# A chunked recurrence: diagonal blocks of 16x16 solved on GpSimd instead of 8x8, and keys turned by VectorE and DMAs instead of TensorE

### What is the reference?

```python
def wkv_scan(r, w, k, v, a, b, s0, reverse):
    def step(S, xs):
        r_t, w_t, k_t, v_t, a_t, b_t = xs
        sa = jnp.einsum('bhvk,bhk->bhv', S, a_t)
        S = S * w_t[:, :, None, :] + sa[..., None] * b_t[:, :, None, :] + v_t[..., None] * k_t[:, :, None, :]
        return S, jnp.einsum('bhvk,bhk->bhv', S, r_t)
    xs = tuple(jnp.swapaxes(t, 0, 1) for t in (r, w, k, v, a, b))
    s_T, o = lax.scan(step, s0.astype(jnp.float32), xs, reverse=reverse)
    return jnp.swapaxes(o, 0, 1), s_T
...
    for d, (s0, rev) in enumerate(((s0_f, False), (s0_b, True))):
        ...
        o_d, s_d = wkv_scan(rf.reshape(shp), decay.reshape(shp), k_d.reshape(shp), vf.reshape(shp),
                            -kk, kk * a_h, s0, rev)
```

### What does the change do?

The blocks that GpSimd solves are 16x16, so that 14 columns instead of 6 are eliminated, each by a multiply and an add; there are 80 blocks, one in each partition. The lowest joining level on TensorE is dropped. The `bk` jobs are dropped too: VectorE transposes the scaled keys in 32x32 squares into `flips`, and eight DMAs per unit put the squares in their places in `bktok`, whose layout is now key by chunk. The order of the jobs in `plan` is rewritten, and the masks, scratch shapes and semaphore counts follow.

```diff
-    SB = 8
-    FIRST_LV, LAST_LV = 2, 4
+    SB = 16
+    NBK, STRIDE = 2 * NCK * CK // SB, SB * CK + SB
+    FIRST_LV, LAST_LV = 3, 4
     LEVELS = range(FIRST_LV, LAST_LV + 1)
     STEPS = 2 * (SB - 2)
-    MOVED, ZEROS = 5 * 16, NT * 16
+    MOVED, ZEROS = 6 * 16, NT * 16
...
-        items = [w0, a0, w1, a1, s0, "slot", "scan", sc[0], "slot", sc[1], "slot", sc[2], turn0, "slot", sc[3], turn1, "slot", lv["x", 0, 2], sc[4], "slot", lv["x", 1, 2], "slot", "removal",
-                 lv["d", 0, 2], bk[0], "slot", lv["d", 1, 2], "slot", "exp_in", lv["x", 0, 3], bk[1], "slot", lv["x", 1, 3], "exp_inv", "slot", "pad_b", lv["d", 0, 3], bk[2], "slot", "half0",
-                 lv["d", 1, 3], "exp_ex", "slot", "half1", "pad_k", lv["x", 0, 4], vt[0], "slot", "decay", lv["x", 1, 4], "slot", "far", lv["d", 0, 4], vt[1], "slot", "pad_a", lv["d", 1, 4], "slot", "slot"]
+        items = [w0, a0, w1, a1, s0, "slot", "scan", sc[0], "slot", sc[1], "slot", sc[2], "slot", sc[3], turn0, "slot", sc[4], turn1, "slot", "slot", "removal",
+                 lv["x", 0, 3], "flip0", "slot", lv["x", 1, 3], "slot", "exp_in", "slot", lv["d", 0, 3], "flip1", "slot", "half0", lv["d", 1, 3], "exp_inv", "slot", "half1", "pad_b", "slot",
+                 "exp_ex", lv["x", 0, 4], "slot", "pad_k", lv["x", 1, 4], vt[0], "slot", "decay", "slot", "far", lv["d", 0, 4], vt[1], "slot", "pad_a", lv["d", 1, 4], "slot", "slot"]
...
                 for h in range(2):
-                    sp.dma_start(lb_d[h, 0:CK * NCK * CK].rearrange("(s c t) -> s c t", s=CK, t=CK), sc[HEADS[h], u % NS, :, 0, 0:CK]).then_inc(moved, 16)
+                    dst = lb_d[h].rearrange("(c y) -> c y", c=NCK)[:, 0:CK * CK].rearrange("c (s t) -> s c t", t=CK)
+                    sp.dma_start(dst, sc[HEADS[h], u % NS, :, 0, 0:CK]).then_inc(moved, 16)
                 sp.wait_ge(moved, ZEROS + MOVED * u + 32)
-                src = lb_d.rearrange("h (b x) -> (h b) x", b=SB)[:, 0:SB * NCK * CK].rearrange("g (n t) -> g n t", t=CK)
-                sp.dma_start(blk[:, 0:SB * NCK * SB].rearrange("g (n k) -> g n k", k=SB), src[:, :, 0:SB]).then_inc(moved, 16)
+                src = lb_d.rearrange("h (b y) -> (h b) y", y=STRIDE)[:, 0:SB * CK].rearrange("n (i t) -> n i t", t=CK)
+                sp.dma_start(blk[:, 0:SB * SB].rearrange("n (i k) -> n i k", k=SB), src[:, :, 0:SB]).then_inc(moved, 16)
...
-                sp.dma_start(comp[:].rearrange("p c k -> p (c k)"), tb_d.rearrange("g (i x) -> (g i) x", i=SB)).then_inc(moved, 16)
+                for h in range(2):
+                    src = tb_d[h * NBK // 2:(h + 1) * NBK // 2, :].rearrange("(c b) (i k) -> (b i) c k", c=NCK, k=SB)
+                    sp.dma_start(comp[HEADS[h]], src).then_inc(moved, 16)
+
+            def swap_blocks(u):
+
+                sp.wait_ge(flipped, 2 * (u + 1))
+                for h in range(2):
+                    for n in range(2):
+                        for m in range(2):
+                            sp.dma_start(bktok[DH * h + HB * m:DH * h + HB * m + HB, u % NS, HB * n:HB * n + HB], flips[DH * h + HB * n:DH * h + HB * n + HB, m]).then_inc(swapped, 16)
...
                 blocks_out(u)
                 blocks_back(u)
+                swap_blocks(u)
...
-                    shape = [2 * SB, SB - 1 - j if v % 2 else j, NCK, j if v % 2 else SB - 1 - j]
-                    part = prod[:, 0:shape[1] * NCK * shape[3]].rearrange("g (i c k) -> g i c k", c=NCK, k=shape[3])
+                    shape = [NBK, SB - 1 - j if v % 2 else j, j if v % 2 else SB - 1 - j]
+                    part = prod[:, 0:shape[1] * shape[2]].rearrange("n (i k) -> n i k", k=shape[2])
                     if s:
                         pool.wait_ge(tinit, n + 2 * s)
-                    nc.gpsimd.tensor_tensor(part, t[:, rows, :, j:j + 1].to_broadcast(shape), t[:, j:j + 1, :, cols].to_broadcast(shape), ALU.mult).then_inc(tinit, 1)
+                    nc.gpsimd.tensor_tensor(part, t[:, rows, j:j + 1].to_broadcast(shape), t[:, j:j + 1, cols].to_broadcast(shape), ALU.mult).then_inc(tinit, 1)
                     pool.wait_ge(tinit, n + 2 * s + 1)
-                    nc.gpsimd.tensor_tensor(t[:, rows, :, cols], t[:, rows, :, cols], part, ALU.add).then_inc(tinit, 1)
+                    nc.gpsimd.tensor_tensor(t[:, rows, cols], t[:, rows, cols], part, ALU.add).then_inc(tinit, 1)
...
-                elif kind == "bk":
-                    pe.wait_ge(bkp_done, 2 * u + 2)
-                    for i in range(min(8, 2 * NCK - 8 * b)):
-                        mm = heads(bank[:, i * DH:(i + 1) * DH], bk[:, u % 2, 8 * b + i, :], eye[:], True, True)
...
                     if i == 0:
-                        emptied([("bk", 2, v), ("vt", 1, v - v % 2), ("sc", NCK // 2 - 1, v)])
+                        pe.wait_ge(swapped, SWAPS * (v + 1))
+                        emptied([("vt", 1, v - v % 2), ("sc", NCK // 2 - 1, v)])
...
-                        heads(zv, bktok[:, n, NCK + c, :], vk, True, False, skip_group_check=True)
+                        heads(zv, bktok[:, n, :, NCK + c], vk, True, False, skip_group_check=True)
...
-                        heads(zv, bktok[:, n, c, :], usb[:, k, :], False, True, skip_group_check=True)
+                        heads(zv, bktok[:, n, :, c], usb[:, k, :], False, True, skip_group_check=True)
...
+            def flip(u, which):
+
+                dve.wait_ge(bkp_done, 2 * u + which + 1)
+                if which == 0 and u:
+                    dve.wait_ge(swapped, SWAPS * u)
+                cols = slice(which * NCK, which * NCK + NCK)
+                for n in range(2):
+                    f = nc.vector.transpose(flips[:, n, :, cols].rearrange("p i c -> p c i"), bk[:, u % 2, cols, HB * n:HB * n + HB])
+                f.then_inc(flipped, 1)
```

More of the change, by code:

```diff
@@ L270, in recurrence_constants @@
     ch.link(nc.gpsimd.memset(join[:], 1.0))
[L271 to L281, removed]
+    n = hb // 2
+    for rows in groups:
+        m = join[rows, 4, :].rearrange("p (b n) -> p b n", n=n)
+        ch.link(nc.gpsimd.affine_select(out=m, in_=m, compare_op=ALU.is_ge, fill=0.0, base=0,
+                                        pattern=[[-n, hb // n], [0, n]], channel_multiplier=1))
+        ch.link(nc.gpsimd.affine_select(out=m, in_=m, compare_op=ALU.is_ge, fill=0.0, base=n - 1,
+                                        pattern=[[n, hb // n], [0, n]], channel_multiplier=-1))
+    ch.link(nc.gpsimd.tensor_scalar(kept[:, 0, 0, :], join[:, 4, :], 1.0, None, ALU.mult))
+    ch.link(nc.gpsimd.tensor_tensor(join[:, 4, :], join[:, 5, :], join[:, 4, :], ALU.subtract))
     for g, rows in enumerate(groups):
@@ L284, in recurrence_constants @@
             ch.link(nc.gpsimd.memset(half[rows, h:h + 1], 1.0 if h == g % 2 else 0.0))
-    for i in (3, 4):
-        for h in range(2):
-            ch.link(nc.gpsimd.tensor_scalar(kept[:, i, h, :], join[:, i, :], half[:, h:h + 1], None, ALU.mult))
+    for h in range(2):
+        ch.link(nc.gpsimd.tensor_scalar(kept[:, 4, h, :], join[:, 4, :], half[:, h:h + 1], None, ALU.mult))
     ch.link(nc.gpsimd.memset(kept[:, 5:7], 0.0))
@@ L1156, in plan @@
         sc = [("sc", b, u) if now else None for b in range(NCK // 2)]
-        bk = [("bk", b, u) if now else None for b in range(3)]
         vt = [("vt", b, u) if now and u % 2 == 0 else None for b in range(2)]
@@ L1169, in kept_items @@
         if u >= NU:
-            skip |= {"half0", "half1", "far"}
+            skip |= {"half0", "half1", "far", "flip0", "flip1"}
         return [i for i in items if i is not None and i not in skip]
@@ L1205, in on_act @@
     def on_act(key):
-        return key[0] in ("w", "a", "s0", "vt", "bk")
+        return key[0] in ("w", "a", "s0", "vt")
     RANK = [sum(on_act(m) == on_act(key) for m in JOBS[:g + 1]) + on_act(key) for g, key in enumerate(JOBS)]
@@ L1227, in block_rwkv @@
         aq = sb("aq", [P, NQ, NCK, 2, CK])
-        bktok = sb("bktok", [P, NS, 2 * NCK, DH])
+        bktok, flips = sb("bktok", [P, NS, DH, 2 * NCK]), sb("flips", [P, 2, HB, 2 * NCK])
         vtok = sb("vtok", [P, 3, NCK, DH])
         sc = sb("sc", [P, NS, NCK, 2, 2 * CK])
-        blk, prod, comp = sb("blk", [2 * SB, 81 * SB]), sb("prod", [2 * SB, 12 * NCK]), sb("comp", [P, NCK, SB])
+        blk, prod, comp = sb("blk", [NBK, SB * SB + SB]), sb("prod", [NBK, SB * SB // 4]), sb("comp", [P, NCK, SB])
         tt, tm, xm = sb("tt", [P, NCK, HB]), sb("tm", [P, NCK, HB]), sb("xm", [P, NCK, CK])
@@ L1251, in block_rwkv @@
             ("wd", "we", "ud", "ue", "zd", "oe", "sr"))
-        shifted = sem("shifted")
+        shifted, flipped, swapped = sem("shifted"), sem("flipped"), sem("swapped")
         fo_out, osum_done, o_out = sem("foout"), sem("osum"), sem("oout")
@@ L1255, in block_rwkv @@
         NLOAD, NLOADW = 4 * 16, 6 * 16
-        MADE = 1
+        MADE, SWAPS = 1, 8 * 16
         def ready(v, i):
@@ L1294, in blocks_out @@
                 for h in range(2):
```

(39 more changed lines are left out.)

### Where does the old version spend its time?

How to read it: one execution, slowest core, us unless ns; L and a number is a source line. 1 busy time by engine, 2 the same in 40 slices (tenths; PEclk the granted TensorE clock), 3 DMA queues, 4 the chain that set the end, 5 groups by cost and what they waited for, 6 DMA issues and landing times. The chain is left out here.

```text
span 2943.8 us, 60987 instructions
## 1 busy us (share of the span) xinstructions
PE 2691.4 (91%) x26020; PEld 1538.1 (52%) x26020; DVE 1306.2 (44%) x2324; ACT 558.2 (19%) x1552; POOL 485.5 (16%) x654
## 2 busy tenths in 40 slices
PE   5699989999979599999889999999999999999996
PEld 1367767666657589998744444333333333333332
DVE  1667576676626466665323114422233232222333
ACT  2100011022005355555422111100000000000002
POOL 0104000000015466675131000000000000000000
PEclk8899999999989789999989999999999999999998
DMA  9567555544627312211098878899999999999999
GB/s 408 223 211 212 191 171 196 215 179 179 220 63 154 134 40 48 68 49 45 21 355 339 306 291 341 314 400 403 403 403 404 404 399 394 401 404 405 405 413 353
DMA packets 263749, 777.50 MB, mean 264 GB/s; under 512 B 99986, under 2 KB 161065, under 8 KB 195329
## 3 DMA queue, kind: packets, MB, share of 16 engines
q1 hardware_dynamic: 251216, 712.63, 64.2%
q0 software_dynamic: 11968, 61.92, 7.0%
q10 hardware_dynamic: 368, 0.10, 0.0%
HBM read 707.81 MB, written 66.77 MB: 263 GB/s over the span
## 5 line engine op out<-in xcount | busy, mean ns | idle before, releaser
L2276 PE MATMUL oe_ps<-experts_ring,tail_arena 128*32 128x512 f32 x4096 | 500.2, 603 | 43.2 <-DMA experts_ring<-in_w_up 43.1
L620 DVE SCALAR_TENSOR_TENSOR pj_macc<-pj_mring,head_cond_t,pj_macc 128x1024 f32<-128x1024 f32 x240 | 297.0, 1278 | 186.5 <-DMA pj_mring<-in_w_ada 186.5
L2276 PEld LDWEIGHTS oe_ps<-experts_ring,tail_arena 128*32 128x32 f32 x4096 | 150.7, 111 | 341.2 <-issue 340.1
L732 PE MATMUL pj_ps<-head_hT,head_ring_in 128*128 128x320 f32 x1104 | 312.1, 436 | 6.6 <-DVE head_hT L593 4.2
L2309 PE MATMUL oe_ps<-experts_ring,oe_hidt 128*32 128x512 f32 x2880 | 312.0, 592 | 0.0
L2284 PE MATMUL oe_ps<-experts_ring,tail_arena 128*32 128x512 f32 x2048 | 272.2, 598 | 0.0
L732 PEld LDWEIGHTS pj_ps<-head_hT,head_ring_in 128*128 128x128 f32 x1104 | 210.8, 191 | 96.0 <-DVE head_hT L593 6.6
L2648 DVE SCALAR_TENSOR_TENSOR oe_hid_s<-oe_hid_s,oe_gcol_s,oe_ps 128x512 f32<-128x512 f32 x16 | 12.0, 747 | 534.6 <-ACT oe_hid_s L2490 534.6
L2381 PE MATMUL oe_ps<-experts_ring,tail_arena 128*128 128x512 f32 x480 | 220.8, 609 | 17.4 <-DMA experts_ring<-in_w_out 12.9
L732 PE MATMUL pj_ps<-pj_t,pj_s 128*128 128x320 f32 x736 | 210.3, 439 | 7.0 <-DVE pj_t L599 7.0
L2309 PEld LDWEIGHTS oe_ps<-experts_ring,oe_hidt 128*32 128x32 f32 x2880 | 108.0, 110 | 201.0 <-issue 201.0
(11 more groups left out here) (414 smaller groups left out, 3952.7 us busy)
## 6 DMA issues: line engine op xcount, KB each, us to landing
experts_ring<-in_w_gate SPq DMA_DIRECT2D x128, 1024.0 KB, 23.9
experts_ring<-in_w_up SPq DMA_DIRECT2D x128, 1024.0 KB, 26.2
experts_ring<-in_w_down SPq DMA_DIRECT2D x128, 1024.0 KB, 22.6
experts_ring<-in_w_out SPq DMA_DIRECT2D x68, 1024.0 KB, 7.3
pj_mring<-in_w_ada SPq DMA_DIRECT2D x64, 1024.0 KB, 9.7
head_ring_in<-in_w_in SPq DMA_DIRECT2D x23, 2048.0 KB, 8.5
ada_ring<-in_w_ada SPq DMA_DIRECT2D x16, 2048.0 KB, 19.5
scratch_z<-pj_stage POOLq DMA_DIRECT2D x19, 640.0 KB, 8.0
```

What stands on the lines that cost most here:

```text
L620: a = nc.vector.scalar_tensor_tensor(acc, w, scalar, acc, ALU.mult, ALU.add)
L732: mm = pe.matmul(bank(name, b)[:, 0:TH], a[:, k, :], h[:, k, :], start=(k == 0), stop=(k == KH - 1))
L2276: pe.matmul(ps[32 * i:32 * i + 32, bank, :], xe[:, k, GROUPS[i % 2]], w[:, kk * DE + 512 * (i // 2):kk * DE + 512 * (i // 2) + 512], start ...
```

### How long did it take before?

| what | us |
|---|---|
| time before, median of 3 runs | 2950.79 (2949.8 to 2956.48) |
| the profiled execution, its own time | 2945.5 |
| its span in the profile | 2943.8 |
| TensorE busy in the stretch 1100 to 1200 | 94.61 |
| VectorE busy in that stretch | 61.51 |
| ScalarE busy in that stretch | 56.01 |
| GpSimd busy in that stretch | 62.80 |

### What was predicted before the run?

The loop of SyncE sending, GpSimd solving and SyncE returning blocks was taken as the bound: 32.4 us with loads, about 27.5 otherwise, some 30 on average, taken as 29.3 against 26.8 over fifteen units: +38 us, 2988 us, range 2920 to 3030.

### Faster or slower?

New time over old: 1.026, so slower.

The changed kernel took 3027.32 us (median; 3020.44 to 3034.5), the kernel before 2950.3 us beside it: a ratio of 1.026 with a 95% interval of 1.0229 to 1.0291, 77 us slower.

The account below looks back on a forecast made before the run.

Parts of the forecast that it names:

- the direction: Whole kernel: slower was given a chance of 0.70, faster 0.24, same 0.06.
- That TensorE would not set the pace: Recurrence: TensorE loses 5.7 us a unit, which would save 91 us if it alone set the pace; expected not to.
- That the solve would grow by 5 us: GpSimd's solve in each unit: 28 dependent operations instead of 12, estimated 5 us longer (3 to 7).
- that length and not size is paid: GpSimd's solve: small tiles would not make operations cheap, as one on 16x60 elements still took 0.41 us.
- The issue of the key transfers: SyncE, between return and next sending: eight transfers a unit, about 3.2 us at 0.4 us an issue.
- The units with loads: Every second unit, input loads behind the key transfers: 0.7 + 3.2 + 6.6 + 15.2 + 5 + 1.7 = 32.4 us.
- The units without loads: The other units, with result stores (1.3 us) instead of input loads: the loop takes about 27.5 us.
- slack of 9 us: Before SyncE's sending of the blocks: part of the added time may hide under the present 9 us of idleness.
- Rounding the sum down: Average unit: some 30 us from the terms, taken as 29.3 instead of 26.8 over fifteen units, +38 us.
- What lies outside the fifteen units: Kernel before and after the repeating units: the prediction gave no term; its +38 us came from fifteen units.
- That VectorE would stay near even: VectorE in the recurrence: it trades its dropped evictions for the transposes and stays near even.
- The other side of the forecast: GpSimd operations under 0.3 us, SyncE issues hidden: loop closes in 24.5 us, kernel near 2915 us; faster had chance 0.24.

### Why the prediction had the direction right and the size wrong

The forecast was 2988 us, 38 us slower, in a range of 2920 to 3030; 3027 was measured, 77 us slower. Two steps carry the miss: the units without input loads were put too short, at 27.5 us where 30.0 were measured, and nothing was put for what lies outside the units, which was 27 us. Here are all its steps.

**The main cause.** Every unit of the recurrence closes a circle: GpSimd solves the diagonal blocks, SyncE brings them back, the next unit's block products are made and sent, and are solved in turn. The change lengthened that circle at two places at once. The solve took 11.1 us instead of 6.9, and in units with input loads SyncE sent the next blocks 15.3 us after the solve's end instead of 12.5, because eight key transfers stood ahead of the loads. Return to return grew from 27.5 to 32.7 us with loads and from 26.9 to 30.0 without. With the key transfers moved into the solve the kernel took 2987 us, with the solve cut to twelve operations (so part of the inverse was left out) 2968 us, with both 2957 us, beside 2950 before: 70 of the 77 us go with these two terms. The cut solve took 5.7 us in that last kernel, a little less than the 6.9 before.

**That TensorE would not set the pace: right.** It lost four block jobs and eighty recorded matmuls against the identity a unit, 5.7 us of work, and the kernel became slower. The change that only made the blocks larger, with that half of TensorE's relief, took 2971 us.

**That the solve would grow by 5 us: nearly right.** It grew by 4.2 us. From sending to the issue of the first transfer back, 20.2 us were forecast and 18.0 with loads, 18.7 without, were measured, as sending to solve start also fell, from 8.1 and 8.3 to 6.9 and 7.5 us. The reason, that length and not size is paid, held in part. An operation on 14 elements a partition had a mean of 250 ns, one on 56 elements 309 ns, so four times the elements cost a quarter more. But the operations before, on 60 to 120 elements, had a mean of 472 ns, those after 311: with 28 instead of 12 the solve grew by 1.6 times and not by 2.3. The Trainium skill, GPSIMD Engine Reference, section "3.1 Elementwise — side-by-side cycle accounting", puts a dispatch through two software stages and a join of all eight cores on each instruction; the trace agrees in that 14 elements already cost 250 ns, and shows neither stage by itself.

**The issue of the key transfers: sized wrong.** It was put at 0.4 us each, 3.2 us for eight, from the spacing of the neighbouring loads. It took 5.07 and 5.78 us in the two units shown, 5.9 on average over the sixteen, 0.73 us each. The transfers that return the blocks, now two, took 1.3 to 1.9 us, where one had taken 0.34.

**The units with loads: the right number by luck.** 32.4 us were forecast and 32.7 measured, but from return to sending it was 13.1 us where 10.5 were put, and from sending to return 19.6 where 21.9 were put. The two errors cancelled.

**The units without loads: the step that failed most in its reasoning.** They were put at 27.5 us (the terms as given add up to 27.1), with SyncE's queue free some 5.5 us after the return and the sending right then. They took 30.0. The queue was free only 8.9 us after the return, for the key transfers and the returns were sized too small. And a second path ended at the same time, 10.8 us after the solve's end beside 10.6 for the queue: GpSimd shifts the next rates only after the solve, VectorE's scan waits for them, and the block products come after the scan. With the key transfers moved into the solve the queue was free 5.7 us earlier there, but the products were not, and such a unit still took 28.4 us. Of the 4.3 us by which the solve grew, 3.1 came through, although the wait before the sending had looked like slack of 9 us. Most of it was no idleness to spend but the length of another path in the same circle.

**Rounding the sum down: wrong.** The terms gave 30 us a unit, and 29.3 was taken, as part was expected to hide. Measured were 30.7 on average from the first to the last return (26.6 before): 62 us in fifteen units where 38 were forecast, 24 of the 51 us that the profiled executions show beyond the forecast.

**What lies outside the fifteen units: put at nothing, and 27 us.** The other half of the miss is here. In the profiled executions 27 of the 89 us lie outside: 6 before the recurrence begins, 3 ahead of the first return, 8 in the drain after the last, and 8.5 in the output projection behind it. The drain ran in part at a granted clock of 0.61 to 0.83. Why the projection took longer stays open. The same stretch of it took 344.8 us before and 345.2 to 354.2 in the seven other kernels, and the order does not follow their changes: it was 354.2 with the key transfers moved and 345.2 with the solve cut as well.

**That VectorE would stay near even: right for its busy time, which was not the point.** It dropped 2.3 us of evictions and small transposes a unit and got four transposes of 0.83 us, 3.3 us. In program order the state update of the sequential chain stands behind two of the transposes. In the kernel with the key transfers moved and the solve cut, TensorE stood 1.31 us before it in most units, and after the pause the granted clock was 0.50 where it had been 1.00, so 1.2 instead of 2.4 GHz. In the changed kernel itself the longest pauses came from the queue: VectorE stood 5.41 us for a load issued behind the key transfers, and TensorE 3.71 us behind VectorE, again with 0.50 after it. The Trainium skill, TensorE: Matmul & The Clock Gate, section "What's actually happening", says that the throttled clock is the default and activity releases it; the trace agrees, with 0.50 after the pause and 1.00 before.

**The other side of the forecast,** 2915 us if the operations were under 0.3 us and the issues hid: the operations were near that, with a mean of 0.31 us, and it would still not have come. With the key transfers hidden and the solve cut to 5.7 us the kernel took 2957 us. One eater of TensorE's saving of 5.7 us a unit is shown by a run: the turned keys are read with a stride of 20 elements as weights. With contiguous tiles of zeros in their place the same kernel took 2940 us, 16 us less. The rest stays open. As an estimate from the rows of 1100 to 1400 us, the granted clock of 0.94 instead of 1.00 is worth 1.6 us a unit, and the waits for the state, 18.8 us against 5.4 before, 1.2 us. The transposes are not shown to be their cause: with only the blocks made larger, so without any, TensorE waited 21.1 us for the state, and with only the keys turned on VectorE, so with all of them, 4.3 us. No run took the transposes away alone, and none kept the old order of the jobs with the larger blocks.

### What carries over to other kernels?

When work moves between engines in a pipelined loop, do not sum engines; find the circle that the data closes from one turn to the next, on every path through program order, and ask of each added term whether it lies in it. A wait just ahead of the term is no slack until it is known which other path ends there. Issue side transfers while the circle waits for another engine (here, during the solve: one line, 40 us back), and look for long operations that stand ahead of a short one that a sequential chain waits for (read from the trace here; no run moved them).

### What did the runs show of the hardware that was not expected?

- Reading weights with a stride of 80 bytes slowed TensorE's small f32 matmuls: a mean of 226 ns before and 294 ns after, over the whole recurrence; and 290 ns at a mean granted clock of 0.94, against 231 ns at the same clock once the tiles were contiguous. The Trainium skill, SBUF — State Buffer, section "Door 1: The DMA port swizzle (why `[64,N]` ≈ `[32,N]`)", says that accesses within one line of 16 bytes run at full rate and each step to another line pays; the trace agrees in direction, with these numbers.
- A DMA of 32 partitions with 2,560 bytes each within the chip's SBUF took 0.59 us of SyncE's queue in most cases, with one or two of each eight at 1.2 us or more, 0.63 to 0.85 us on average over eight; the load of 320 KB of `kk` took 0.43 us.
- The granted clock fell from 1.00 to 0.50 after a pause of TensorE as short as 1.31 us that followed a stretch of 95% busy. The length of the pause did not decide it alone: in the kernel with only the blocks made larger TensorE stood 2.85 us (until 1164.76), and the clock was 1.00 before the pause and for the 4 us behind it.
